# Expert stages of a three-block transformer: an extra weight buffer, and two buffers instead of four for gathered rows

## The chip, the core and the metric

The kernel runs on one core of one Trainium2 chip. The metric is the device time of one launch in microseconds; lower is better. The core has a matrix engine (PE), a vector engine (DVE), a scalar engine (ACT), a general engine (POOL, which here issues gathers and scatters) and a queue engine (SP, which here issues the weight loads). Each engine works through its own list of instructions in order and waits on semaphores. Sixteen DMA engines move data for all of the queues together.

## The reference

A long program for one sequence of 1024 tokens of width 1024 (batch 1, fp32): a first block with a dense MLP, then two layers of a second block, each of which ends in a mixture of experts. The change is in those two expert stages, which compute this:

```python
def ec_moe(h, w_router, w_gate, w_up, w_down):
    b, s, d = h.shape
    cap = EC_FACTOR * s // N_EXPERTS                  # 2 * 1024 // 16 = 128
    logits = jnp.einsum('bsd,de->bse', h, w_router).astype(jnp.float32)
    aff = jax.nn.softmax(logits, axis=-1)
    gates, idx = lax.top_k(aff.transpose(0, 2, 1), cap)
    xs = jax.vmap(lambda hb, ib: hb[ib])(h, idx)
    g = jnp.einsum('becd,edf->becf', xs, w_gate)
    u = jnp.einsum('becd,edf->becf', xs, w_up)
    y = jnp.einsum('becf,efd->becd', jax.nn.silu(g) * u, w_down)
    y = y * gates[..., None].astype(y.dtype)
    return jax.vmap(lambda ib, yb: jnp.zeros((s, d), yb.dtype).at[ib.reshape(-1)].add(yb.reshape(-1, d)))(idx, y)
```

Every one of 16 experts picks its 128 best tokens, gathers their rows (128 x 1024), multiplies them by two 1024 x 512 matrices and one 512 x 1024 matrix, and adds the result to the rows it came from.

## The kernel before

The whole program is one launch. Stage follows stage, with a barrier of the engines between them. An expert stage (`moe_stage`, once for each layer; stage 0 and stage 1 below) has two parts.

**The choice of tokens.** PE computes the logits, and DVE finds the 128 best tokens of each expert in 16 rounds of maximum, index and replace. The tile `lt` holds the logits on their way to a transposition, which the semaphore `lt_turned` marks as done. At the end the token numbers lie in `rows`, and `sel_in` is raised.

**The experts.** Their weights come through a ring of four slots in SBUF (`Ring`, `RING` = 4). A slot is 128 x 4096 fp32, 2 MB, and holds one matrix: gate, up or down. In memory they lie in the order g0 u0 g1 u1 d0 g2 u2 d1 g3 u3 d2 and so on: 48 loads. SP issues a load as soon as ACT has released the slot that it goes to (`Ring.feed`, `release`), which happens when PE has finished the product with the matrix in it. The first four are issued in the stage ahead. Since products are taken in three passes of a high and a low part, ACT first copies each slot into a rounded high part (`cast`, line 4365), and DVE writes the low part back into the slot (`low`, line 4459).

PE's order in the steady state is set by `body`. For the turn of expert j it is: product G of expert j+1; transposition of the first half of the rows of expert j+2 (`turn_x(j+2, 0)`, line 4309); transposition of expert j's hidden values; product U of expert j+1; transposition of the second half of the rows of j+2; product Y of expert j in two halves. ACT scales and evicts each half of Y to `y` (line 4444) and raises `y_in`.

The gathered rows lie in `xs`, which has four buffers of 128 x 1024. POOL's order is: gathers for experts 0 to 3, and then for each expert e: wait for both halves of y (`y_in`), scatter-add y into the rows of x in memory (line 4256), gather the rows of expert e+4 (line 4247), wait until the scatter has landed. Each DMA of POOL has a one-column addition ahead of it (`taker`, line 4237) that carries the wait.

`turn_x` writes both halves of an expert's rows to the same PSUM bank, `xt_ps`; the second half is written once ACT and DVE have read the first.

The last expert of each stage is treated apart (its y is not scattered by the loop). The turns are written as a loop of `TURNS` = 4 with four experts in each, the last turn unrolled (`per_turn`).

Of the kernel before, what the change touches and what calls it, by code (L numbers as in the profile page):

```python
# [6 lines left out]
F32 = mybir.dt.float32  # L7
# [81 lines left out]
class Ring:  # L89
# [3 lines left out]
    def __init__(self, nc, ctx, w_all):  # L93
# [4 lines left out]
        self.issued = self.used = self.shift = 0  # L98
        self.limit = self.total

    def skip(self, count):

        assert self.issued == self.used
        self.shift += count

# [18 lines left out]
    def feed(self, sp, upto=None):  # L124

        upto = min(self.used + RING if upto is None else upto, self.limit - self.shift)
# [6 lines left out]
        while self.issued < upto:  # L133
            g = self.issued
            turns = (upto - g) // RING
            if g % RING == 0 and g >= RING and turns > 1:
                with sp.Fori(0, turns) as i:
                    for j in range(RING):
                        sp.wait_ge(self.free, i * RING + (g + j - RING + 1))
                        sp.dma_start(self.buf[:, j, :], self.w[bass.ds(i * RING + (g + j + self.shift), 1), :, :]  # L140
                                     .rearrange("o p n -> (o p) n")).then_inc(self.ready[j], 16)
                self.issued += turns * RING
            else:
                load(g, g + self.shift, g - RING + 1 if g >= RING else None)
# [3992 lines left out]
def moe_stage(nc, m, layer, keep_last, out=None):  # L4137


    with Stage(nc, f"moe{layer}") as st:  # L4140
        NE, CAP, EJ, K4 = 16, P, 4, 4
        TURNS = NE // EJ
        first = m["ring"].take(3 * NE)
        LAST = NE - 1
        wr, wr_wide = m["wr"], st.sb("wr_wide", [P, KD, 32])
        lt, add_up = st.sb("lt", [P, S]), st.sb("add_up", [P, NE])
# [8 lines left out]
        xs = st.sb("xs", [P, EJ, D])  # L4155
# [18 lines left out]
        xs_in, add_up_in = [st.sem(f"xs_in{b}") for b in range(EJ)], st.sem("add_up_in")  # L4174
# [5 lines left out]
        if keep_last:  # L4180
            tokens, y_high, y_low, gain = last_rows(m, (first + 3 * NE - 2) % RING)
# [14 lines left out]
        def w_views(n, k):  # L4196

            high, low = w_high[n % RING], buf_r[:, (first + n) % RING, :]
            return [v.rearrange("p (k n) -> p k n", k=k) for v in (high, low)]
# [28 lines left out]
        def _(pool):  # L4228
# [13 lines left out]
            def gather(e):  # L4242

                if e >= EJ:
                    pool.wait_ge(xt_in, 2 * (e - EJ + 1) + 1)
                take_wait(e)
                pool.indirect_dma_start(xs[:, e % EJ, :], None, m["h"], bass.IndirectOffsetOnAxis(ap=rows[:, e:e + 1], axis=0))\
                    .then_inc(xs_in[e % EJ], 16)

            start(pool, y_gone)  # L4250
            for e in range(EJ):
                gather(e)
            for e in range(LAST if keep_last or out is not None else NE):
# [4 lines left out]
                if e + EJ < NE:  # L4258
                    gather(e + EJ)
# [15 lines left out]
        def _(pe):  # L4275
# [25 lines left out]
            def turn_x(i, j, half):  # L4301

                b = j % EJ
                if half == 0:
                    pe.wait_ge(xs_in[b], i * 16 + 16 * (j // EJ + 1))
                pe.wait_ge(xt_in, i * (2 * EJ) + 2 * j + half + 1)
                for k in range(4):
                    kk = 4 * half + k
                    ins = pe.transpose(TP[:, k, :], xs[:, b, kk * P:(kk + 1) * P], ids[:])
                ins.then_inc(xt_done, 1)  # L4310

            def product(i, j, what, done, n):
# [5 lines left out]
                w = w_views(n, KD)  # L4318
# [5 lines left out]
            for half in range(2):  # L4324
                turn_x(0, 0, half)
# [6 lines left out]
            def body(i, more):  # L4332

                for j in range(EJ):
                    nxt, after = more or j + 1 < EJ, more or j + 2 < EJ
                    if nxt:
                        product(i, j + 1, G, g_done, 3 * j + 2)
# [7 lines left out]
                    if nxt:  # L4345
                        product(i, j + 1, U, u_done, 3 * j + 3)
# [3 lines left out]
                    w = w_views(n, K4)  # L4350
# [8 lines left out]
            per_turn(pe, TURNS, body)  # L4359

        @block.scalar
        def _(act):
            def cast(i, n):
                m["ring"].wait(act, first + n, i, SLOTS)
                act.activation(w_high[n % RING], buf[:, (first + n) % RING, :], ACT.Copy).then_inc(w_cast, 1)  # L4365
# [15 lines left out]
            def take_x(i, j, half):  # L4381
                n = 2 * j + half
                act.wait_ge(xt_done, i * (2 * EJ) + n + 1)
                act.activation(x_high[:, j % 2, 4 * half:4 * half + 4, :], TP[:, :, :], ACT.Copy).then_inc(xt_cast, 1)
# [442 lines left out]
```

## Time and profile before

| | us |
|---|---|
| device time, median of 3 runs | 3892.43 |
| lowest and highest of the 3 | 3886.58, 3893.5 |
| span of the profiled execution | 3884.4 |
| PE busy | 3578.4 (92%) |
| DVE busy | 2522.3 (65%) |
| ACT busy | 1854.0 (48%) |
| POOL busy | 255.5 (7%) |

The profile is one execution. Its own device time is not given, only the span from its first to its last instruction, which is 8.0 us under the median; what lies around the span is launch and end. Shares are means over the whole program, most of which the change does not touch. Stage 0 of the experts runs from about 2367 us to 2748 us of the span, stage 1 from about 3470 us to its end. Busy time of PE overlaps itself, as matmuls are pipelined: the distance of two starts tells more than a duration. "Issue" as a releaser means that no wait is seen.

### The profile page before, as it was taken

The page shows a single profiled execution, that of the slowest core. Times are in us where ns is not written, and L with a number is a line of the kernel's source. Part 1 is how long each engine was busy: PE and PEld are TensorE (multiplying, and loading weights), DVE is VectorE, ACT ScalarE, POOL GpSimd, SP SyncE. Part 2 cuts the span into 40 slices and gives each one's busy share as a digit, 9 for nine tenths or more (in the row PEclk, how much of TensorE's full clock was granted, in tenths as well). Part 3 has the DMA queues.
Part 4 walks back from the last instruction along what each step waited for, and adds up shares of the span by engine and source line. Part 5 has one row for each costly group of instructions (what it writes and reads, how often), then busy time and mean ns, then how long its engine had stood idle before and what let it go on. Part 6 is the DMA issues. An engine that isn't in the chain of part 4 may idle for free. (4 is left out here: it accounts for less than half of the span.)

```text
span 3884.4 us, 57831 instructions
## 1 busy us (share of the span) xinstructions
PE 3578.4 (92%) x23078; PEld 2954.4 (76%) x23078; DVE 2522.3 (65%) x3931; ACT 1854.0 (48%) x2531; POOL 255.5 (7%) x178
## 2 busy tenths in 40 slices
PE   7999999999999999999999995999888999976996
PEld 5778888777777888877997784777787877765774
DVE  4477673498767667666325645778665766547776
ACT  4224432287334444443215742677436766533775
POOL 0000000000000000000000000233000000002342
PEclk9999999999999999999999997999899999998998
DMA  5011225532513337752413232899623130135998
GB/s 208 28 50 60 87 71 189 187 121 85 182 60 139 149 141 287 261 207 89 145 45 131 62 141 104 329 365 368 200 52 117 37 131 29 48 133 207 366 366 283
DMA packets 229433, 607.63 MB, mean 156 GB/s; under 512 B 30456, under 2 KB 130600, under 8 KB 211136
## 3 DMA queue, kind: packets, MB, share of 16 engines
q1 hardware_dynamic: 212896, 546.91, 38.4%
q0 software_dynamic: 13168, 55.16, 5.0%
q8 instruction: 173, 2.83, 0.3%
q10 hardware_dynamic: 3120, 2.10, 0.2%
q14 instruction: 76, 0.62, 0.1%
HBM read 483.38 MB, written 120.73 MB: 156 GB/s over the span
## 5 line engine op out<-in xcount | busy, mean ns | idle before, releaser
L4459 DVE TENSOR_TENSOR ring_r<-ring,oN_r 128x4096 fp32r<-128x4096 f32 x48 | 212.5, 4427 | 64.5 <-ACT oN_r L4365 64.5
L4459 DVE TENSOR_TENSOR ring_r<-ring,hT_r 128x4096 fp32r<-128x4096 f32 x48 | 212.3, 4424 | 62.1 <-ACT hT_r L4365 62.1
L4365 ACT ACTIVATE hT_r<-ring 128x4096 fp32r<-128x4096 f32 x48 | 174.0, 3630 | 73.1 <-DMA ring<-in_w_all 72.9
L4365 ACT ACTIVATE oN_r<-ring 128x4096 fp32r<-128x4096 f32 x48 | 174.1, 3630 | 68.0 <-DMA ring<-in_w_all 67.2
L171 PE MATMUL scans_G<-ring_r 128*128 128x512 f32 x512 | 204.6, 400 | 0.0
L1433 DVE CUSTOM_DVE_ANT_0 oN<-heads_scores,heads_table 128x1024 f32<-128x1024 f32 x128 | 156.1, 1220 | 42.5 <-issue 42.5
L173 PE MATMUL scans_G<-ring_r 128*128 128x512 f32 x448 | 175.1, 391 | 0.0
L172 PE MATMUL scans_G<-hT_r,ring_r 128*128 128x512 f32 x448 | 175.0, 391 | 0.0
L4237 POOL TENSOR_TENSOR moe_taker<-moe_zero 128x1 f32<-128x1 f32 x64 | 136.5, 2133 | 433.7 <-ACT moe_y L4444 394.0
L1388 ACT ACTIVATE oN<-oN,heads_nm 128x1024 f32<-128x1024 f32 x128 | 146.7, 1146 | 23.4 <-DVE heads_nm L1433 20.2
L172 PE MATMUL mlp_ps<-mlp_room_r,ring_r 128*128 128x512 f32 x384 | 150.4, 392 | 0.0
L1351 PE MATMUL heads_turned<-identity,oN 128*128 128x128 f32 x1024 | 140.6, 280 | 2.6 <-ACT oN L1384 1.5
L1351 PEld LDWEIGHTS heads_turned<-identity,oN 128*128 128x128 f32 x1024 | 110.0, 141 | 37.5 <-issue 29.6
L171 PE MATMUL even_gemm_acc<-even_gemm_w_high,ring_r 128*128 128x384 f32 x384 | 133.0, 346 | 3.7 <-DVE ring_r L704 3.7
L1384 ACT ACTIVATE oN<-heads_turned 128x512 f32<-128x512 f32 x128 | 76.3, 596 | 111.6 <-PE heads_turned L1351 111.4
L173 PE MATMUL even_gemm_acc<-even_gemm_w_high,hT_r 128*128 128x384 f32 x384 | 129.3, 337 | 0.0
L1372 PE MATMUL heads_outs<-oN 128*64 128x128 f32 x2048 | 125.9, 276 | 0.1
L1442 DVE COPY oN<-heads_turned 128x512 f32<-128x512 f32 x128 | 88.0, 688 | 50.0 <-PE heads_turned L1351 50.0
L1372 PEld LDWEIGHTS heads_outs<-oN 128*64 128x64 f32 x2048 | 110.5, 137 | 10.8 <-issue 10.8
L171 PEld LDWEIGHTS scans_G<-ring_r 128*128 128x128 f32 x512 | 96.8, 189 | 22.8 <-DVE ring_r L3934 0.2
L2921 ACT ACTIVATE mlp_room<-mlp_room 128x1024 f32<-128x1024 f32 (+1 forms) x40 | 35.6, 889 | 160.9 <-DVE mlp_room L3131 81.2
L171 PE MATMUL mlp_ps<-hT_r,ring_r 128*128 128x512 f32 x256 | 101.1, 395 | 7.5 <-DVE ring_r L3106 4.6
(805 smaller groups left out, 10523.0 us busy)
## 6 DMA issues: line engine op xcount, KB each, us to landing
ring<-in_w_all SPq DMA_DIRECT2D x110, 2048.0 KB, 19.1
hidden_operands<-mlp_room SPq DMA_DIRECT2D x56, 512.0 KB, 2.6
ring<-in_w_mlp SPq DMA_DIRECT2D x38, 512.0 KB, 5.5
ring<-in_w_mlp SPq DMA_DIRECT2D x8, 2048.0 KB, 8.1
ring<-in_w_all SPq DMA_DIRECT2D x12, 1024.0 KB, 6.4
branch_gates<-scans_stg SPq DMA_DIRECT2D x48, 256.0 KB, 2.0
merge_raw<-branch_gates SPq DMA_DIRECT2D x16, 768.0 KB, 5.1
ring<-hidden_operands SPq DMA_DIRECT2D x22, 512.0 KB, 3.5
```

Of the source, the lines that this page charges most:

```text
L171: pe.matmul(out, lh, rh, start=start, stop=False)
L172: pe.matmul(out, lh, rl, start=False, stop=False)
L173: return pe.matmul(out, ll, rh, start=False, stop=stop)
L1351: ins = pe.transpose(TP[:, half, k, :], sc[:, u % 3, kb * P:(kb + 1) * P], m["ident"][:])
L1372: ins = pe.matmul(OR[64 * hd:64 * hd + 64, g % 2, o:o + P], vv, pT[:, (2 * w + hd) % 3, kb, :], start=kb == 0, stop=kb == NT - 1)
L1384: act.activation(pT[:, u % 3, 0:4, :], TP[:, 0, :, :], ACT.Copy).then_inc(ev_act, 1)
L1388: act.activation(sc[:, u % 3, :], sc[:, u % 3, :], ACT.Exp, bias=nm[:, u % 4:u % 4 + 1], scale=-1.0, accum_out=rs[:, u % 8:u % 8 + 1]).the ...
L1433: dve.tensor_tensor_reduce(out=sc[:, u % 3, :], in0=SA[:, 2 * (u % 2):2 * (u % 2) + 2, :].rearrange("p a n -> p (a n)"), in1=table[:], sca ...
L1442: dve.tensor_copy(pT[:, u % 3, 4:8, :], TP[:, 1, :, :]).then_inc(ev_dve, 1)
L4237: pool.tensor_tensor(taker[:, n:n + 1], zero[:], zero[:], ALU.add)
L4365: act.activation(w_high[n % RING], buf[:, (first + n) % RING, :], ACT.Copy).then_inc(w_cast, 1)
L4459: dve.tensor_tensor(buf_r[:, b, :], buf[:, b, :], w_high[n % RING].bitcast(F32), ALU.subtract)\
```

## The change

- The fifth matrix of a stage, d0, no longer goes through the ring. It has a buffer of its own, `extra` (one slot, in whose first quarter `lt` now lies), and SP issues its load once `lt_turned` is raised, before it goes on to feed the ring. The ring then carries 47 loads, and each from g2 on goes to the slot ahead of the one that it went to.
- `xs` has two buffers (`XB`), not four. POOL issues three gathers ahead of its loop (the third waits until the rows of expert 0 are turned), and in its loop gathers for expert e+3, behind the scatter-add of expert e.
- The second half of expert 0's rows is transposed into `at_ps`, a bank that is free then, not into `xt_ps`.
- The first turn of the loop is unrolled as well, since it reads `extra` (`turns_of` in place of `per_turn`).

```diff
+    def leave_out(self, at):
+        assert self.issued <= at
+        self.left_out.append(at)
+        return self.row(at) - 1
+    def row(self, g):
+        return g + self.shift + sum(g >= at for at in self.left_out)
...
-        TURNS = NE // EJ
-        first = m["ring"].take(3 * NE)
+        TURNS, XB, EXTRA = NE // EJ, 2, 4
+        first = m["ring"].take(3 * NE - 1)
+        extra_row = m["ring"].leave_out(first + EXTRA)
...
-        xs = st.sb("xs", [P, EJ, D])
+        extra, extra_r = twin_buffer(nc, st.ctx, f"moe{layer}_extra", [P, SLOT])
+        lt = extra[:, 0:S]
+        xs = st.sb("xs", [P, XB, D])
...
+        def in_ring(n, head):
+            return first + n if head and n < EXTRA else first + n - 1
+        def raw(n, head):
+            return extra[:, :] if head and n == EXTRA else buf[:, in_ring(n, head) % RING, :]
...
+        def turns_of(eng, body):
+            body(0, True, True)
+            with eng.Fori(1, TURNS - 1) as i:
+                body(i, True, False)
+            body(TURNS - 1, False, False)
...
+            sp.wait_ge(lt_turned, 1)
+            sp.dma_start(extra[:, :], m["w_all"][extra_row, :, :]).then_inc(extra_in, 16)
             m["ring"].feed(sp)
...
             def gather(e):
-                if e >= EJ:
-                    pool.wait_ge(xt_in, 2 * (e - EJ + 1) + 1)
+                if e >= XB:
+                    pool.wait_ge(xt_in, 2 * (e - XB + 1) + 1)
...
-            for e in range(EJ):
+            for e in range(XB + 1):
                 gather(e)
             for e in range(LAST if keep_last or out is not None else NE):
                 pool.wait_ge(y_in, 2 * (e + 1) + 2)
                 take_wait(NE + e)
                 pool.indirect_dma_start(m["x1"], bass.IndirectOffsetOnAxis(ap=rows[:, e:e + 1], axis=0), y[:, e % 2, :],
                                         None, compute_op=ALU.add).then_inc(added, 16)
-                if e + EJ < NE:
-                    gather(e + EJ)
+                if e + XB + 1 < NE:
+                    gather(e + XB + 1)
                 pool.wait_ge(added, 16 * (e + 1))
...
-            for half in range(2):
-                turn_x(0, 0, half)
+            turn_x(0, 0, 0)
+            turn_x(0, 0, 1, AP_)
             product(0, 0, G, g_done, 0)
...
-                        if half:
+                        if half and not (head and j == 0):
                             m["ring"].release(act)
```

POOL's list in stage 0, from its first gather (`moe0_xs` are the gathered rows, `x_rows` the rows that the scatters add to). Before:

```order
L4247 DMA moe0_xs<-h_rows,moe0_rows 128x1024
L4237 TENSOR_TENSOR moe0_taker<-moe0_zero 128x1
L4247 DMA moe0_xs<-h_rows,moe0_rows 128x1024
L4237 TENSOR_TENSOR moe0_taker<-moe0_zero 128x1
L4247 DMA moe0_xs<-h_rows,moe0_rows 128x1024
L4237 TENSOR_TENSOR moe0_taker<-moe0_zero 128x1
L4247 DMA moe0_xs<-h_rows,moe0_rows 128x1024
L4237 TENSOR_TENSOR moe0_taker<-moe0_zero 128x1
L4256 DMA x_rows<-moe0_y,moe0_rows 1024x1024
L4237 TENSOR_TENSOR moe0_taker<-moe0_zero 128x1
L4247 DMA moe0_xs<-h_rows,moe0_rows 128x1024
```

And the same place of POOL's list in the changed kernel:

```order
L4280 DMA moe0_xs<-h_rows,moe0_rows 128x1024
L4270 TENSOR_TENSOR moe0_taker<-moe0_zero 128x1
L4280 DMA moe0_xs<-h_rows,moe0_rows 128x1024
L4270 TENSOR_TENSOR moe0_taker<-moe0_zero 128x1
L4280 DMA moe0_xs<-h_rows,moe0_rows 128x1024
L4270 TENSOR_TENSOR moe0_taker<-moe0_zero 128x1
L4289 DMA x_rows<-moe0_y,moe0_rows 1024x1024
L4270 TENSOR_TENSOR moe0_taker<-moe0_zero 128x1
L4280 DMA moe0_xs<-h_rows,moe0_rows 128x1024
```

The gather behind the scatter of expert 0 was the fifth, for expert 4, and is now the fourth, for expert 3; so it goes on, one expert less ahead at every place.

SP's list at the start of stage 0 (the engine that issues the weight loads). Before:

```order
L4204 DMA moe0_token_ids<-in_alibi 128x1024
L131 DMA ring<-in_w_all 128x4096
L137 UNCONDITIONAL_BRANCH
L137 ISA
L140 ISA
L140 DMA ring<-in_w_all 128x4096
```

And in the changed kernel:

```order
L4235 DMA moe0_token_ids<-in_alibi 128x1024
L4237 DMA moe0_extra<-in_w_all 128x4096
L142 DMA ring<-in_w_all 128x4096
L148 UNCONDITIONAL_BRANCH
L148 ISA
L151 ISA
L151 DMA ring<-in_w_all 128x4096
```

One load came in ahead of the first that waits for a released slot; that one was d0 and is now g2.

## Rows read from the trace of the kernel before

**Rows 1.** Engines in stretches of expert stage 0: length, busy us (count), clock, DMA.

```profile
core 0: us, PE busy (x) PEld busy (x) DVE busy (x) ACT busy (x) POOL busy (x), PEclk, DMA share, GB/s
2367.00:2420.00 53.00, 11.52 (x63) 6.14 (x64) 43.73 (x106) 17.29 (x9) 0.09 (x1) 0.53 0.08 32
2441.00:2461.00 20.00, 18.37 (x95) 15.41 (x94) 14.21 (x9) 12.69 (x8) 0.00 (x0) 1.00 0.77 281
2461.00:2481.00 20.00, 19.88 (x94) 16.21 (x93) 16.29 (x8) 13.62 (x10) 9.83 (x4) 1.00 1.00 377
...
2701.00:2721.00 20.00, 19.77 (x92) 15.73 (x91) 16.36 (x8) 14.75 (x12) 4.87 (x2) 1.00 1.00 365
```

**Rows 2.** Timeline of POOL, stage 0: start, us, engine, line, operation, idle before it.

```profile
2463.51 2.86 POOL L4237 TENSOR_TENSOR moe_taker<-moe_zero 128x1 f32<-128x1 f32 x1 [37.48 <-ACT moe_y L4444]
...
2468.55 5.12 POOL L4247 DMA_INDIRECT moe_xs<-h_rows,moe_rows  x1 [0.16 <-issue]
2483.69 3.28 POOL L4237 TENSOR_TENSOR moe_taker<-moe_zero 128x1 f32<-128x1 f32 x1 [10.02 <-ACT moe_y L4444]
...
2493.19 0.98 POOL L4247 DMA_INDIRECT moe_xs<-h_rows,moe_rows  x1 [0.16 <-issue]
...
2503.74 3.28 POOL L4237 TENSOR_TENSOR moe_taker<-moe_zero 128x1 f32<-128x1 f32 x1 [9.57 <-ACT moe_y L4444]
...
2509.13 0.98 POOL L4247 DMA_INDIRECT moe_xs<-h_rows,moe_rows  x1 [0.15 <-issue]
...
2721.50 3.28 POOL L4237 TENSOR_TENSOR moe_taker<-moe_zero 128x1 f32<-128x1 f32 x1 [14.22 <-ACT moe_y L4444]
```

**Rows 3.** Timeline of POOL, stage 1: the same two places.

```profile
3567.84 3.12 POOL L4237 TENSOR_TENSOR moe_taker<-moe_zero 128x1 f32<-128x1 f32 x1 [38.94 <-ACT moe_y L4444]
...
3828.85 3.28 POOL L4237 TENSOR_TENSOR moe_taker<-moe_zero 128x1 f32<-128x1 f32 x1 [15.27 <-ACT moe_y L4444]
```

**Rows 4.** Timeline of PE, stage 0: transposes of gathered rows, first product.

```profile
2427.40 0.66 PE L4309 MATMUL moe_xt_ps<-identity,moe_xs 128*128 128x128 f32 x4 [1.41 <-DVE moe_x_low L4517]
...
2429.51 0.47 PE L171 MATMUL moe_g_ps<-oN_r,moe_x_high 128*128 128x512 f32 x1 [1.46 <-issue]
...
2450.17 0.60 PE L4309 MATMUL moe_xt_ps<-identity,moe_xs 128*128 128x128 f32 x4
...
2467.89 0.60 PE L4309 MATMUL moe_xt_ps<-identity,moe_xs 128*128 128x128 f32 x4
```

**Rows 5.** The third of those turns, timeline of PE.

```profile
2486.02 0.60 PE L4309 MATMUL moe_xt_ps<-identity,moe_xs 128*128 128x128 f32 x4
```

**Rows 6.** Line 4247, the gathers, over the whole span: us from issue to landing.

```profile
L4247 POOL DMA_INDIRECT moe_xs<-h_rows,moe_rows x32: 953/984/5196, 2421.0 to 3792.4; - x32
DMA to landing us min/median/max: 6.0/14.9/20.3
```

**Rows 7.** Line 4247, one gather at 2425.1 us, ahead of the weight stream.

```profile
DMA to landing us min/median/max: 6.1/6.1/6.1
```

**Rows 8.** Line 4247, one gather at 2588.7 us, within the weight stream.

```profile
DMA to landing us min/median/max: 10.9/10.9/10.9
```

**Rows 9.** Waits of PE, 2420 to 2760 us: us in total, times, longest.

```profile
PE moe_xt_ps L4309 <- DMA moe_xs<-h_rows,moe_rows: 8.5, 4, 2.7
```

**Rows 10.** Timeline of SP, stage 0: the load of d0.

```profile
2435.32 0.33 SPq L131 DMA_DIRECT2D ring<-in_w_all  x1
```

**Rows 11.** Timeline of ACT: the cast of d0.

```profile
2443.34 3.62 ACT L4365 ACTIVATE oN_r<-ring 128x4096 fp32r<-128x4096 f32 x1 [1.09 <-DMA ring<-in_w_all]
```

**Rows 12.** Short stretches: engines, granted clock, DMA share, GB/s.

```profile
2419.00:2420.00 1.00, 1.00 (x6) 1.00 (x6) 0.66 (x5) 0.00 (x0) 0.09 (x1) 0.50 0.00 0
...
2423.00:2424.00 1.00, 1.00 (x7) 1.00 (x7) 0.00 (x0) 0.00 (x0) 0.84 (x3) 0.60 0.78 238
...
2746.00:2748.00 2.00, 0.00 (x0) 0.00 (x0) 0.75 (x1) 0.32 (x1) 0.00 (x0) 1.00 1.01 397
2748.00:2750.00 2.00, 1.32 (x3) 1.16 (x4) 0.01 (x1) 1.34 (x1) 0.00 (x0) 0.52 0.99 326
```

More of the change, by code:

```diff
@@ L134, in feed @@
             g = self.issued
-            turns = (upto - g) // RING
+            turns = (min([upto] + [at for at in self.left_out if at > g]) - g) // RING
             if g % RING == 0 and g >= RING and turns > 1:
@@ L143, in feed @@
             else:
-                load(g, g + self.shift, g - RING + 1 if g >= RING else None)
+                load(g, self.row(g), g - RING + 1 if g >= RING else None)
                 self.issued += 1
@@ L4180, in moe_stage @@
         if keep_last:
-            tokens, y_high, y_low, gain = last_rows(m, (first + 3 * NE - 2) % RING)
+            tokens, y_high, y_low, gain = last_rows(m, (first + 3 * NE - 3) % RING)
             token_ids, mark, ids_in = st.sb("token_ids", [P, S]), st.sb("mark", [P, 1]), st.sem("ids_in")
@@ L4194, in final_tile, with low_of, w_views @@
             return m["oN"][:, t, :] if t < NT else xs[:, 0, :]
-        def w_views(n, k):
-            high, low = w_high[n % RING], buf_r[:, (first + n) % RING, :]
-            return [v.rearrange("p (k n) -> p k n", k=k) for v in (high, low)]
+        def in_ring(n, head):
+            return first + n if head and n < EXTRA else first + n - 1
+        def raw(n, head):
+            return extra[:, :] if head and n == EXTRA else buf[:, in_ring(n, head) % RING, :]
+        def low_of(n, head):
+            return extra_r[:, :] if head and n == EXTRA else buf_r[:, in_ring(n, head) % RING, :]
+        def w_views(n, k, head):
+            return [v.rearrange("p (k n) -> p k n", k=k) for v in (w_high[n % RING], low_of(n, head))]
+        def turns_of(eng, body):
[3 more added lines that the diff above has]
+            body(TURNS - 1, False, False)
         @block.sync
@@ L4358, in body, with cast @@
                         ins.then_inc(y_done, 1)
-            per_turn(pe, TURNS, body)
+            turns_of(pe, body)
         @block.scalar
         def _(act):
-            def cast(i, n):
-                m["ring"].wait(act, first + n, i, SLOTS)
-                act.activation(w_high[n % RING], buf[:, (first + n) % RING, :], ACT.Copy).then_inc(w_cast, 1)
+            def cast(i, n, head=True):
+                if head and n == EXTRA:
+                    act.wait_ge(extra_in, 16)
+                else:
+                    m["ring"].wait(act, in_ring(n, head), i, SLOTS)
+                act.activation(w_high[n % RING], raw(n, head), ACT.Copy).then_inc(w_cast, 1)
             cast(0, 0)
@@ L4407, in up @@
                 m["ring"].release(act)
-            for half in range(2):
-                take_x(0, 0, half)
+            take_x(0, 0, 0)
+            take_x(0, 0, 1, AP_)
             gate(0, 0)
@@ L4525, in gated @@
                 dve.nop().then_inc(gu_free, 1)
-            for half in range(2):
-                low_x(0, 0, half)
+            low_x(0, 0, 0)
+            low_x(0, 0, 1, AP_)
             low(0, 1)
@@ L4534, in _, with body @@
             low_x(0, 1, 1)
-            def body(i, more):
+            def body(i, more, head):
                 for j in range(EJ):
```

68 lines of the change are left out of this document (35 added, 33 removed).

## Prediction, made before the changed kernel ran

> **What bounds the kernel now.** I read the expert stages by stretches first [rows 1]. While the tokens are chosen, the DMA engines stand still (share 0.08 from 2367 to 2420 us). In the first 20 us of the weight stream they are busy to 0.77, and from 2461 us to 2721 us to 1.00, at 365 to 377 GB/s. PE is busy to 90% and more there too, so two resources stand close together, and a fifth matrix loaded in the idle time looks like a load saved.
>
> Then I read POOL's timeline, since the change moves its gathers. Each time it begins its work for expert e when ACT has evicted y: at 2463.51 for expert 0 and at 2721.50 for expert 13, which is 257.99 us in 13 turns, 19.85 us a turn [rows 2]. In stage 1 it is 3567.84 to 3828.85, 261.01 us, 20.08 us a turn [rows 3]. The gather for expert e+4 is issued behind the scatter: at 2468.55, 2493.19 and 2509.13, that is 5.04, 9.50 and 5.39 us after POOL began [rows 2]. The long case is a one-column addition that waits while DVE writes a low part. Of the 24 gathers in the two loops 18 are like the short cases and 6 like the long one.
>
> PE turns the rows of expert 2 at 2450.17, of expert 3 at 2467.89 [rows 4] and of expert 4 at 2486.02 [rows 5]. So the gather for expert 4, issued at 2468.55, has 17.5 us to land. It lands in 6.0 to 20.3 us, 14.9 in the median [rows 6]; alone on the engines one took 6.1 [rows 7], and the quickest whose landing is known within the stream 10.9 [rows 8]. Even now PE waits 4 times for such a gather in stage 0, 8.5 us in all, at most 2.7 [rows 9]. This is the fact that decides: the four buffers have no slack to give.
>
> **The change part by part.** *The gathers.* POOL now gathers for expert e+3 where it gathered for e+4. The place in POOL's list is the same, behind y of expert e and its scatter, but the rows are wanted one turn of PE earlier. On the trace of before the gather issued at 2468.55 would be that for expert 3, and PE wants those rows at 2467.89 [rows 2, 4]: they are wanted before the gather is issued. PE works in order, so behind that wait stand the transposition of the hidden values, product U, and product Y, on whose eviction POOL waits for its next gather. That closes a circle: POOL begins, gather issued, gather landed, PE turns the rows, U, Y, eviction, POOL begins. Nothing in it overlaps, so its sum is the length of a turn:
>
> - From PE's turn of the rows to POOL's beginning: 2450.17 to 2463.51, 13.3 us, and in the next turn 2467.89 to 2483.69, 15.8 us, in which ACT also stood waiting for a weight [rows 2, 4]. With the weights long landed, the first applies. But PE will have stood still for some 10 us before it. At the end of stage 0 the clock was still at its full level (2.4 GHz) while PE stood still from 2746 to 2748, and at 0.52 from 2748 on; and at the start of the stage PE, busy from 2419 on, ran at 0.50 (1.2 GHz) and rose only at 2423 to 2424 [rows 12]. Four microseconds at half speed do two microseconds' work: 2.0 us on top, 15.3. Bounds 13.3 and 17.8 (15.8 + 2.0).
> - From POOL's beginning to the issue of the gather: bounds 5.0 and 9.5, and I take 5.4, as in three turns of four.
> - From issue to landing: bounds 6.0 and 14.9. Now at least two weight loads are always in flight. In the slower turn the DMA engines have 19.85 us of work in over 30 us; when the gather is issued, about one load and the scatter are in flight. I take 10.9, the quickest within the stream [rows 8].
>
> The sum is 15.3 + 5.4 + 10.9 = 31.6 us a turn. The waits hit experts 3 to 15, 13 turns a stage, 26 in all: 26 x 31.6 = 821.6 us, where there were 257.99 + 261.01 = 519.0. That costs **302.6 us**.
>
> Where row and rule differ: a gather of 512 KB took 6.1 us with nothing else than the gathers ahead of it [rows 7]. The Trainium skill (DMA: Bandwidth & Descriptors, "Anatomy of one DMA — SWDGE (gpsimd) path") gives a DMA from this engine 2.0 us plus its bytes at 436 GB/s, which is an estimated 3.2 us here; a turn would be 23.9 us and the cost 102 us. The same page ("Queues, rings and completion order") has each DMA engine take turns between its queues a packet at a time, so a gather beside one load would get about half of the engine; no row shows that apart.
>
> *The load of d0 in idle time.* Issued at 2435.32 [rows 10], d0 was waited for by ACT until 2443.34 [rows 11]: 8.0 us alone. Now it lands in the idle stretch. At 377 GB/s, 2 MB are 5.6 us of the saturated stream, and the one gather more that falls into the stream gives back 512 KB, 1.4 us. So it is worth between 0 and 4.2 us a stage if the stream is the bound. With turns of 31.6 us against 19.85 us of DMA work it isn't any more, and I take 0. SP's new wait on `lt_turned` delays nothing, as SP's next load waits for a released slot till 2435.32 anyhow.
>
> *Two banks for the first rows.* PE waited 1.41 us before the second half of expert 0's rows, since DVE had to read the first out of the same bank; the first product started at 2429.51 [rows 4]. That wait goes, and ACT and DVE take the second half straight behind the first. Bounds 0 and 1.4; I take 1.4 in each stage, 2.8 us off.
>
> *The unrolled turn* issues the same instructions; I take 0. The last two experts of a stage have no gather to wait for and cost what they do now.
>
> In sum +302.6 - 2.8 = +299.8 us. The profiled span of 3884.4 us becomes 3884.4 + 299.8 = 4184.2, and with the 8.0 us by which the median exceeds it, **4192 us**.
>
> **The rivals.**
> - *The gathers land as slowly as now* (14.9 us), because a load that fills a just released slot always falls beside them. For it: U and Y release a slot each just ahead of the gather. Against it: the load on the engines falls by a third. The turn is 35.6 us, the cost 406.6, the time 3892.4 + 406.6 - 2.8 = 4296 us.
> - *The gathers land as fast as with idle engines*, and the clock doesn't fall: 13.3 + 5.0 + 6.1 = 24.4 us a turn, 26 x 24.4 - 519 = +115, 4005 us. For it: ring loads may all have landed by then. Against it: no gather in the stream was seen below 10.9 us, with the scatter just ahead of it in the same queue. (By the Trainium skill's figure above it would be 3992 us.)
> - *PE stays at its lower clock all through.* The first term at most doubles, to 26.6 us: 26.6 + 5.4 + 6.1 to 10.9 is 38.1 to 42.9 us a turn, 4361 to 4486 us. Against it: the clock rose within some 4 us of busy time [rows 12].
> - *Faster.* If the gathers were no wait at all, the stream would stay the bound and end 4.2 us earlier, and the banks give 1.4: 2 x 5.6 = 11.2 us off, 3881 us. It decides at the gather's landing: within some 4.4 us of POOL's beginning (2463.51 to 2467.89) it is hidden; the issue alone takes 5.0. A case of this side is left only if I have misread which turn wants which rows.
> - *The change doesn't do what it says*: d0 lands early but the ring gets no lead, since Y of expert 0 now releases no slot. That is already in my 0, and would alone be within 0.2%.
>
> **How the numbers follow.** Forecast 0.62; slow landings 0.18; fast landings 0.08; cold clock 0.06; faster 0.03; the rest 0.03. All but the fourth of the named rivals and a part of the rest are slower. Around the forecast a microsecond more or less a turn is 26 us. The range reaches from turns of 26.5 us (4059 us) to 37.6 us (4348 us): it takes in the slow landings, and leaves out the fast ones, the cold clock and the faster case, 0.17 together. All bounds at once would be 24.3 us and 42.2 us a turn, 4002 and 4468 us; that all three terms lie at one end together I leave out. Differences under 0.2% (8 us) can't be told from no change here. Faster 0.03, same 0.01, slower 0.96.
>
> **What would show it.** In the waits of PE, `moe_xt_ps` waiting for the DMA `moe_xs<-h_rows` should grow from 8.5 us to some 120 to 170 us in each stage, 13 times, about 10 to 13 us each. POOL should begin every 31.6 us. The share of the DMA engines in the stretches should fall from 1.00 to about 0.6 to 0.7, and the granted clock to 0.5 for part of each turn. ACT should hardly wait for weights any more. The cast of d0 should wait for no DMA, and 1.4 us should be gone at the start of each stage. Everything outside the expert stages should stay. I am wrong if PE's wait for rows stays as small as now, and my sizes are wrong if the gather lands in 6 or in 15 us, not in 11.

## The result, and the profile of the changed kernel

| | before | changed |
|---|---|---|
| device time, median of 5 runs, us | 3889.4 | 4199.67 |
| lowest and highest, us | 3886.58, 3893.5 | 4195.76, 4203.75 |
| span of the profiled execution, us | 3884.4 | 4197.1 |

The changed kernel is slower: ratio 1.0795, 95% interval [1.0782, 1.0809]. The forecast was 4192 us. The spans differ by 312.7 us.

First the timeline of POOL in stage 0 of the changed kernel: start, duration, engine, line, operation, idle time before it and what ended it.

```profile
2463.39 2.41 POOL L4270 TENSOR_TENSOR moe_taker<-moe_zero 128x1 f32<-128x1 f32 x1 [24.45 <-ACT moe_y L4481]
...
2467.01 4.32 POOL L4270 TENSOR_TENSOR moe_taker<-moe_zero 128x1 f32<-128x1 f32 x1
2471.48 1.00 POOL L4280 DMA_INDIRECT moe_xs<-h_rows,moe_rows  x1 [0.16 <-issue]
2494.27 2.27 POOL L4270 TENSOR_TENSOR moe_taker<-moe_zero 128x1 f32<-128x1 f32 x1 [21.79 <-ACT moe_y L4481]
2496.70 1.58 POOL L4289 DMA_INDIRECT x_rows<-moe_y,moe_rows  x1 [0.15 <-issue]
...
2498.67 0.99 POOL L4280 DMA_INDIRECT moe_xs<-h_rows,moe_rows  x1 [0.16 <-issue]
2525.95 2.26 POOL L4270 TENSOR_TENSOR moe_taker<-moe_zero 128x1 f32<-128x1 f32 x1 [26.29 <-ACT moe_y L4481]
```

POOL begins for expert 0 where it did before (2463.39, before 2463.51 in [rows 2]), and then every 32 us: it is at expert 13 at 2879.73, so 416.34 us for 13 turns, 32.03 us each. Stage 1 runs from 3724.53 to 4140.49, 32.00 us a turn. Against [rows 2, 3] that is 158.35 and 154.95 us more, 313.3 in all: the whole difference of the spans lies in these 26 turns.

Then the timeline of PE, the turns of rows of experts 2, 3 and 4 (they answer to [rows 4, 5]):

```profile
2450.14 0.60 PE L4343 MATMUL moe_xt_ps<-identity,moe_xs 128*128 128x128 f32 x4
...
2478.26 1.12 PE L4343 MATMUL moe_xt_ps<-identity,moe_xs 128*128 128x128 f32 x4 [10.25 <-DMA moe_xs<-h_rows,moe_rows]
...
2510.80 1.11 PE L4343 MATMUL moe_xt_ps<-identity,moe_xs 128*128 128x128 f32 x4 [11.99 <-DMA moe_xs<-h_rows,moe_rows]
```

PE stood from 2468.0 on (10.25 us before 2478.26), 3.5 us before its gather was even issued at 2471.48. The waits of PE from 2410 to 2960 us, against [rows 9]:

```profile
PE moe_xt_ps L4343 <- DMA moe_xs<-h_rows,moe_rows: 155.4, 13, 12.5
```

On the page the same wait is the largest idle time that PE has, and the transfer stands first of the names in the chain that ended last:

```profile
DMA moe_xs<-h_rows,moe_rows 4%; POOL moe_taker L4270 1%; PE moe_u_ps L182 1%; PE moe_u_ps L183 1%; PE moe_u_ps L184 1%; PE moe_y_ps L184 1%; PE moe_y_ps L182 1%; PE moe_y_ps L183 1%; PE moe_xt_ps L4343 1%; POOL x_rows L4289 0%; DVE ring_r L4495 0%; DVE moe_idx L4527 0%; PE moe_at_ps L4377 0%; DVE moe_work L4529 0%; DVE moe_vals L4526 0%
...
L4343 PE MATMUL moe_xt_ps<-identity,moe_xs 128*128 128x128 f32 x248 | 50.6, 340 | 311.6 <-DMA moe_xs<-h_rows,moe_rows 310.8
```

The line of the gathers over the span (against [rows 6]) shows that half of them land 12.1 us or more after issue:

```profile
L4280 POOL DMA_INDIRECT moe_xs<-h_rows,moe_rows x32: 976/986/4975, 2422.3 to 4113.1; - x32
...
DMA to landing us min/median/max: 4.4/12.1/13.3
```

And the stretches of the changed kernel, with the columns of [rows 1]. The last and longest, 2530 to 2690, answers to the saturated stream there; the short ones go through one stall of PE, which ends at 2510.80:

```profile
core 0: us, PE busy (x) PEld busy (x) DVE busy (x) ACT busy (x) POOL busy (x), PEclk, DMA share, GB/s
...
2498.00:2500.00 2.00, 0.81 (x4) 0.35 (x2) 0.90 (x1) 1.54 (x2) 1.50 (x3) 1.00 1.02 434
2500.00:2502.00 2.00, 0.00 (x0) 0.00 (x0) 2.00 (x1) 0.00 (x0) 0.00 (x0) 0.71 0.92 127
2502.00:2510.00 8.00, 0.00 (x0) 0.00 (x0) 1.52 (x1) 0.00 (x0) 0.00 (x0) 0.50 0.99 367
2510.00:2512.00 2.00, 1.20 (x6) 1.20 (x7) 0.00 (x0) 0.04 (x1) 0.00 (x0) 0.50 0.03 10
2512.00:2514.00 2.00, 2.00 (x8) 1.71 (x7) 1.25 (x2) 1.75 (x3) 0.00 (x0) 0.50 0.00 0
2514.00:2516.00 2.00, 2.00 (x9) 1.61 (x8) 0.13 (x1) 2.00 (x1) 0.00 (x0) 0.87 0.00 0
2516.00:2518.00 2.00, 2.00 (x10) 1.69 (x9) 1.04 (x1) 0.92 (x1) 0.00 (x0) 1.00 0.03 8
2530.00:2690.00 160.00, 100.26 (x421) 82.10 (x420) 79.75 (x35) 70.20 (x46) 25.10 (x21) 0.80 0.66 229
```

Read with PE's timeline: PE stands from 2498.8, and the clock is at 0.71 in 2500 to 2502 and at 0.50 (1.2 GHz) from 2502. PE starts again at 2510.80, and the clock is back at 1.00 from 2516. The DMA engines, at share 1.00 in this place before, are at 0.66 over many turns: busy while PE stands, and idle (0.00 to 0.03) from 2510 to 2518, when PE has started again. ACT's waits for ring loads, 68.7 us of a stage before, are down to 19.9.

### The profile page after: what moved, and what is told of

It is laid out like the page before. It is cut to its first block and busy times, and to the rows that moved or that the text cites. A ratio compares the mean times of both kernels' runs of the same rounds, so it can differ in the third digit from the quotient of the medians.

```text
span 4197.1 us, 57651 instructions
## 1 busy us (share of the span) xinstructions
PE 3612.6 (86%) x23078; PEld 2992.9 (71%) x23078; DVE 2527.7 (60%) x3931; ACT 1857.8 (44%) x2531; POOL 202.3 (5%) x178
## 5 line engine op out<-in xcount | busy, mean ns | idle before, releaser
L4343 PE MATMUL moe_xt_ps<-identity,moe_xs 128*128 128x128 f32 x248 | 50.6, 340 | 311.6 <-DMA moe_xs<-h_rows,moe_rows 310.8
L4343 PEld LDWEIGHTS moe_xt_ps<-identity,moe_xs 128*128 128x128 f32 x248 | 36.3, 172 | 327.2 <-DMA moe_xs<-h_rows,moe_rows 321.8
L4495 DVE TENSOR_TENSOR ring_r<-ring,oN_r 128x4096 fp32r<-128x4096 f32 x46 | 203.5, 4425 | 99.4 <-ACT oN_r L4402 99.4
L4421 ACT ACTIVATE moe_x_high<-moe_xt_ps 128x512 fp32r<-128x512 f32 x62 | 37.1, 599 | 485.1 <-PE moe_xt_ps L4343 485.1
L4553 DVE TENSOR_TENSOR moe_x_low<-moe_xt_ps,moe_x_high 128x512 fp32r<-128x512 f32 x62 | 42.9, 691 | 258.6 <-ACT moe_x_high L4421 252.9
L4270 POOL TENSOR_TENSOR moe_taker<-moe_zero 128x1 f32<-128x1 f32 x64 | 101.0, 1578 | 798.4 <-ACT moe_y L4481 760.1
L1362 PEld LDWEIGHTS heads_turned<-identity,oN 128*128 128x128 f32 x1024 | 109.5, 140 | 37.5 <-issue 29.7
L1383 PEld LDWEIGHTS heads_outs<-oN 128*64 128x64 f32 x2048 | 110.5, 137 | 10.8 <-issue 10.8
```

Source lines behind the costliest of these rows:

```text
L1362: ins = pe.transpose(TP[:, half, k, :], sc[:, u % 3, kb * P:(kb + 1) * P], m["ident"][:])
L1383: ins = pe.matmul(OR[64 * hd:64 * hd + 64, g % 2, o:o + P], vv, pT[:, (2 * w + hd) % 3, kb, :], start=kb == 0, stop=kb == NT - 1)
L4270: pool.tensor_tensor(taker[:, n:n + 1], zero[:], zero[:], ALU.add)
L4343: ins = pe.transpose(to[:, k, :], xs[:, b, kk * P:(kk + 1) * P], ids[:])
L4495: dve.tensor_tensor(low_of(n, head), raw(n, head), w_high[n % RING].bitcast(F32), ALU.subtract)\
```

## The experiments

My theory after the result: the place of the gather in POOL's list (behind y of expert e, for expert e+3) closes the circle of the prediction, and nothing else of the change matters for the loss. The rivals: that two buffers instead of four matter in themselves; that the load of `extra` disturbs something; and, within the circle, that weight loads make the landing slow, or that the clock costs nothing. All ratios are against the kernel before on the same chip.

### What makes the loss: the place or the buffers

The kernel before, with the gather of the changed kernel: one expert less ahead, four buffers kept, no `extra`.

```diff
-            for e in range(EJ):
+            for e in range(EJ - 1):
                 gather(e)
...
-                if e + EJ < NE:
-                    gather(e + EJ)
+                if e + EJ - 1 < NE:
+                    gather(e + EJ - 1)
```

> The kernel before with its four buffers, its ring and its one bank, but gathering for expert e+3 behind the scatter of expert e, as the change does; nothing else. Theory (the place of the gather in POOL's list makes the whole loss): turns of 32 us, PE waiting 13 times a stage for gathered rows, about 310 us in all, 4195 to 4210 us. Rival (the two buffers, that is a gather waiting for a buffer to come free, make the loss): no change, 3889 us. Rival (the extra buffer with the ring's new lead upsets the stream of weights): no change either, 3889 us.

Measured: 4212.38 us, ratio 1.0825 [1.0805, 1.0845]. PE's wait for the rows (stage 0) is that of the changed kernel:

```profile
PE moe_xt_ps L4309 <- DMA moe_xs<-h_rows,moe_rows: 160.0, 13, 13.1
```

So the place of the gather alone makes the loss, with four buffers there and without the extra matrix. (The time is 2 us above the expected range, and the loss 320.7 us where the changed kernel loses 310.3; no run takes these 10 us apart.) The other way round, the changed kernel with its two buffers, but each gather issued as soon as its buffer is free. That moves it ahead of the wait for y, and makes it the gather for expert e+4 again, not e+3:

```diff
-            for e in range(XB + 1):
+            for e in range(XB + 2):
                 gather(e)
             for e in range(LAST if keep_last or out is not None else NE):
+                if e + XB + 2 < NE:
+                    gather(e + XB + 2)
                 pool.wait_ge(y_in, 2 * (e + 1) + 2)
...
-                if e + XB + 1 < NE:
-                    gather(e + XB + 1)
```

> The changed kernel (two buffers, extra weight buffer, two banks) with one thing moved: in the loop the gather for expert e+4 stands ahead of POOL's wait for y of expert e, since its buffer is free once the rows of expert e+2 are turned, which PE does ahead of product Y of expert e. Theory (the loss is the place of the gather, not the number of buffers): the 310 us go, DMA engines at 1.00 again, and what the other two parts are worth shows: 2.6 us for the banks, 0 to 8.4 us for the load of d0 in idle time: 3878 to 3887 us. Rival (two buffers are too few, whatever the place): PE goes on waiting for rows, above 4000 us.

Measured: 3885.55 us, ratio 0.9984 [0.9975, 0.9993]; a second time 3884.77 us, 0.9981 [0.9971, 0.9991]. All of the 310 us are back. PE waits for no gather any more; the longest of its waits in the stage are

```profile
PE moe_xt_ps L4328 <- DVE moe_best L4534: 37.5, 1, 37.5
PE moe_xt_ps L4343 <- DVE moe_x_low L4553: 7.5, 5, 2.4
```

Two buffers are enough if POOL issues when they come free. What neither two nor four can bear is a gather for expert e+3 that waits behind y of expert e and its scatter.

### The parts that were meant to help

The two banks alone, in the kernel before (`turn_x(0, 0, 1, AP_)` and its readers, as in the change):

> The kernel before with the two banks for the rows of expert 0 alone. Theory: 1.3 us less from the first gather to the first product in each stage (as in the trace of the changed kernel), 3886.8 us if it reaches the end. Rival: the weight stream is the bound and starts when the first product is done, so the whole of it moves as well and the gain stays; or the gain is taken up behind, and it is 3889.4 us.

Measured: 3888.16 us, 0.9984 [0.9975, 0.9993], that is 3 to 10 us less than the kernel before. Then the early gathers with two buffers in the kernel before, without `extra` and with one bank (first), and the same with two banks (second):

> The kernel before with two buffers for gathered rows and the gathers as early as in the second run, but no extra weight buffer and one bank. Theory: as many rows ahead as before and issued some 6 us earlier, the stream of weights is the bound, so 3880 to 3890 us. The second run against this one is what the load of d0 and the banks give together: 2.6 us if the lead of the ring is worth nothing, 11 us if a load is saved in each stage.

Measured: 3886.68 us, 0.9987 [0.9978, 0.9996].

> The kernel before with two buffers, early gathers and the two banks, but without the extra weight buffer: the next run less the extra buffer, and nothing else. In the second run the DMA engines stood at 0.32 from 2463 to 2468 us, when the ring has no fifth release to fill. Theory (the ring's lead is idled away there): equal to the next run within 0.1%, 3884 to 3887 us. Rival (one load of 2 MB saved in each stage): 8 to 11 us slower than the next run.

Measured: 3883.72 us, 0.9977 [0.9968, 0.9987], the fastest of all. Its partner in the same series, which differs by having `extra`, is the repeat of the early gathers:

> The second run once more, beside the one above: the changed kernel with the gathers for expert e+4 ahead of the wait for y. 3885.6 us, and faster than the kernel before by 0.1 to 0.2%.

It took 3884.77 us, 1.1 us more. So no gain from a matrix loaded in the idle time shows here, even where the stream is the bound again: the 8 to 11 us of the rival are out, while by the two intervals a gain of up to some 4 us is not. The stretches say where the lead of the ring goes. First the kernel before, then early gathers with `extra` (the first of its two series), then the partner with early gathers and two banks but without `extra`:

```profile
2456.00:2463.00 7.00, 7.00 (x34) 5.77 (x34) 6.40 (x4) 5.06 (x4) 0.00 (x0) 1.00 0.91 339
2463.00:2468.00 5.00, 5.00 (x25) 4.09 (x24) 3.32 (x1) 3.73 (x2) 4.33 (x3) 1.00 0.96 344
2468.00:2474.00 6.00, 6.00 (x33) 5.09 (x32) 5.62 (x3) 5.11 (x5) 5.50 (x3) 1.00 1.03 341
```

```profile
2456.00:2463.00 7.00, 7.00 (x34) 5.80 (x33) 6.19 (x4) 5.32 (x4) 0.39 (x1) 1.00 0.92 344
2463.00:2468.00 5.00, 5.00 (x24) 4.14 (x23) 3.89 (x2) 4.21 (x2) 4.86 (x2) 1.00 0.32 134
2468.00:2474.00 6.00, 6.00 (x32) 5.04 (x32) 5.59 (x3) 4.75 (x4) 5.81 (x3) 1.00 0.78 246
```

```profile
2463.00:2468.00 5.00, 5.00 (x25) 4.10 (x24) 3.54 (x1) 3.88 (x2) 4.38 (x2) 1.00 0.97 364
2468.00:2474.00 6.00, 6.00 (x32) 5.09 (x31) 5.62 (x3) 4.02 (x5) 0.37 (x1) 1.00 0.99 345
```

With `extra` the DMA engines are idle for 4.7 us more from 2463 to 2474 than before (5 x 0.64 + 6 x 0.25), near the 5.6 us at which I had put the load of d0. Without it they stay at 0.97 and 0.99, and the time is the same, so the idle time comes with `extra` and takes its lead away. PE is busy to 100% in all three. That the idle time falls there because product Y of expert 0, which now reads `extra`, releases no ring slot for SP to fill, is my reading of the code and of these rows.

### What the gather's 12 us are

The prediction took 10.9 us for a gather with about one weight load and the scatter in flight. Three kernels leave the weight loads as they are. The first issues the gather ahead of the scatter at the same place, behind the same wait for y:

```diff
                 pool.wait_ge(y_in, 2 * (e + 1) + 2)
+                if e + XB + 1 < NE:
+                    gather(e + XB + 1)
                 take_wait(NE + e)
...
-                if e + XB + 1 < NE:
-                    gather(e + XB + 1)
```

> The changed kernel with the gather for expert e+3 ahead of the scatter of expert e, still behind the wait for y of e. Its turns are 32.0 us: 15.5 from the turned rows to POOL's beginning, 4.4 to the gather's issue, 12.1 to its landing. Theory: the gather is issued at 2.4 us, and its landing is shortened as well, since the scatter's bytes are behind it and not ahead: to 9 or 10 us. Turns of 27 to 28 us, 4070 to 4100 us. Rival: only the loads of weights lengthen the landing; it stays at 12.1, turns of 30.0 us, 4148 us.

Measured: 3986.81 us, 1.0248 [1.0218, 1.0277]. The expectation missed: turns of 23.3 us ((2769.34 - 2466.44) / 13), not 27 to 28. One gather of it, then PE's waits and the landings:

```profile
2513.24 2.28 POOL L4270 TENSOR_TENSOR moe_taker<-moe_zero 128x1 f32<-128x1 f32 x1 [19.49 <-ACT moe_y L4481]
2515.66 0.98 POOL L4280 DMA_INDIRECT moe_xs<-h_rows,moe_rows  x1
```

```profile
PE moe_xt_ps L4343 <- DMA moe_xs<-h_rows,moe_rows: 49.1, 13, 5.0
```

```profile
DMA to landing us min/median/max: 4.2/5.8/11.6
```

POOL issues the gather 2.4 us after it began, not 4.4, and it lands in 5.8 us, not in 12.1. The second kernel puts nothing ahead of the gather at all: the scatter-adds of the loop are left out (its output lacks them).

```diff
-                pool.indirect_dma_start(m["x1"], bass.IndirectOffsetOnAxis(ap=rows[:, e:e + 1], axis=0), y[:, e % 2, :],
-                                        None, compute_op=ALU.add).then_inc(added, 16)
+                pool.nop().then_inc(added, 16)
```

> The changed kernel with the scatter-adds of the loop left out (the sums of the experts but the last are missing from the output; everything else is computed). It prices the scatter in the circle. Theory: issue at about 3.2 us and landing at 8 to 9 us with only weight loads beside it: turns of 27 us, 4070 us, about as much as the run that only moves the scatter behind. Rival: the loads alone make the 12.1 us: turns of 30.8 us, 4168 us.

Measured: 3966.63 us, 1.0196 [1.015, 1.0241], some 100 us under the expectation (4070), which had the landing too long. PE's waits and the landings:

```profile
PE moe_xt_ps L4342 <- DMA moe_xs<-h_rows,moe_rows: 50.9, 13, 4.7
```

```profile
DMA to landing us min/median/max: 4.2/5.7/10.4
```

The gather takes 5.8 us with the scatter behind it, 5.7 without it, 12.1 with the scatter ahead, each time beside weight loads. So some 6.3 of the 12.1 us come with the scatter ahead in POOL's own queue. Beside the gather itself the weight loads cost little: the first gather of the changed kernel, with nothing ahead of it and the DMA engines idle, is its quickest, 4.4 us, so they add some 1.4. (The 6.1 us of [rows 7] had other gathers just ahead.)

But the loads make the scatter long, and the gather waits behind it. At expert 0 of the changed kernel the scatter is issued at 2465.96, when the DMA engines stand idle. These are that stretch, the landing of that scatter, the landings of the 13 scatters from 2490 to 2890 us, and the landing of the gather issued at 2471.48, 5.5 us behind the quick scatter:

```profile
2466.00:2468.00 2.00, 2.00 (x9) 1.32 (x8) 1.14 (x1) 0.82 (x1) 2.00 (x2) 1.00 0.00 0
```

```profile
DMA to landing us min/median/max: 6.2/6.2/6.2
```

```profile
DMA to landing us min/median/max: 10.6/12.1/13.3
```

```profile
DMA to landing us min/median/max: 6.7/6.7/6.7
```

A scatter started on idle engines lands in 6.2 us, one within the loads in 12.1. No run has the scatter ahead of the gather and no weight loads, so how much of the 6.3 us is the scatter's own, and how much the loads beside it, stays open. All this holds for these turns, in which the DMA engines have idle time. In the kernel with early gathers, where they are busy to 0.99 to 1.02 again and the gather has no scatter just ahead, it lands 10.0 us after issue:

```profile
DMA to landing us min/median/max: 4.3/10.0/13.2
```

By these medians I put the 14.9 us of the kernel before [rows 6] at some 4 us more for the full stream (10.0 less 5.8) and some 5 for the scatter ahead (14.9 less 10.0), an estimate, as the kernels also differ in when they issue. By the Trainium skill (DMA: Bandwidth & Descriptors, "Two DMAs through the same engine are not ordered") descriptors of one queue on one DMA engine start in order, and with that the trace agrees: the gather lands 5.8 us after issue ahead of the scatter and 12.1 behind it.

The third issues the gather between the two old places, behind the landing of the scatter of expert e-1 and ahead of the wait for y of expert e:

```diff
+                if e + XB + 1 < NE:
+                    gather(e + XB + 1)
                 pool.wait_ge(y_in, 2 * (e + 1) + 2)
...
-                if e + XB + 1 < NE:
-                    gather(e + XB + 1)
```

> The changed kernel, two buffers, gather for expert e+3, but ahead of the wait for y of expert e (so behind the landing of the scatter of e-1). It lies between the change and the second run: POOL issues it some 16.5 us after it began for e-1, it lands 12 to 15 us later, and the rows are wanted some 25 us after that beginning in an undisturbed turn. Theory (circle over POOL): from one beginning to the next but one 16.5 + 13 + 15 = 45 us, 22.5 us a turn, 26 x 22.5 - 519 = 66 us over the kernel before: 3955 us (3920 to 3990). Rival (any gather less than four ahead costs the full circle): 4200 us. Rival (anything ahead of the wait for y is early enough): 3886 us.

Measured: 3921.25 us, 1.0079 [1.005, 1.0108], turns of 21.7 us, and PE's waits

```profile
PE moe_xt_ps L4343 <- DMA moe_xs<-h_rows,moe_rows: 29.1, 6, 12.0
```

That is at the low end of the expected range (3920 to 3990). The time follows the time of issue in steps: behind the scatter 4200 us, ahead of it 3987, ahead of the wait for y 3921, and as soon as the buffer is free, which is one expert more ahead, 3885.

### What the clock costs in the circle

In the changed kernel PE gets work for the time in which it would stand (three kernels, with 160, 85 and 48 as count), to see whether the granted clock then stays up:

```diff
                     if after:
+                        pe.wait_ge(at_in, i * EJ + (j + 1))
+                        keep_busy(pe, m, AP_[:, 0, :], 85)
                         turn_x(i, j + 2, 0)
```

> The changed kernel with 160 small matmuls into a free bank ahead of PE's wait for gathered rows, in each of the 14 bodies that turn rows. They fill some 9 of the 12 us of waiting. Theory (2 us of each turn are PE at 1.2 GHz after it stood still): the granted clock stays up, the first term falls from 15.5 to about 13.5 us, turns of 30.0 us, 4148 us. Rival: the clock is no part of it, since the eviction of y is paced by ACT and DVE: 4200 us, or more if the filler delays the rows.

Measured: 4836.38 us, 1.2431 [1.2395, 1.2468], turns of 53.4 us. I had mis-sized the filler, so it delayed PE, and this run says nothing on the clock. The second try, still sized wrongly:

> The seventh run with 85 small matmuls instead of 160 ahead of PE's wait for rows: one takes 0.125 us at the full clock (twelve took 1.50 us), not 0.056 as I had reckoned, so that 160 of them outlasted the wait. 85 last 10.6 us, of some 12 of waiting. Theory (PE at 1.2 GHz after standing still costs 2 us a turn): turns of 30 us, about 4148 us. Rival (the clock is not on the circle): 4200 us as with the changed kernel.

Measured: 4367.47 us, 1.1223 [1.1207, 1.124]. The timeline of PE shows why: one call is two instructions, and 85 of them take 19.15 us, 0.225 us each:

```profile
2486.49 19.15 PE L191 MATMUL moe_at_ps<-identity 128*128 128x128 f32 x170
2505.47 0.60 PE L4343 MATMUL moe_xt_ps<-identity,moe_xs 128*128 128x128 f32 x4
```

The time is of no use, but one term is: PE turns the rows at 2505.47 at the full clock and POOL begins at 2518.75, 13.3 us later. The third has the right size:

> The changed kernel with 48 calls of `keep_busy` in each turn, where PE waits for the gathered rows (the output is untouched, PE only works where it would stand). With 85 calls their 170 instructions lasted 19.15 us, so one call takes 0.225 us at the full clock and 48 take 10.8 us: less than the 12.0 us for which PE stands there in the changed kernel. If the clock is part of the circle, as the 2.0 us of my first term say, PE stays at 1.00, the first term falls from 15.5 to the 13.3 us measured with 85 calls, a turn from 32.0 to 29.8 us, and the kernel by 26 x 2.2 = 57 us, to about 4143 us: PE does more work and the kernel is faster. Rival: the clock costs nothing on the circle, as some other step (DVE, ACT) sets the 15.5 us; then turns stay at 32.0 and the time at about 4200 us. If the work itself delays PE, it is above 4200 us.

Measured: 4168.68 us, 1.0723 [1.0703, 1.0744]; 31 us less than the changed kernel, though PE has more to do. Timeline of PE, then of POOL, then the stretch that had a granted clock of 0.80 in the changed kernel:

```profile
2511.72 10.88 PE L191 MATMUL moe_at_ps<-identity 128*128 128x128 f32 x96
2523.45 0.66 PE L4343 MATMUL moe_xt_ps<-identity,moe_xs 128*128 128x128 f32 x4 [0.84 <-DMA moe_xs<-h_rows,moe_rows]
```

```profile
2507.33 2.28 POOL L4270 TENSOR_TENSOR moe_taker<-moe_zero 128x1 f32<-128x1 f32 x1 [20.71 <-ACT moe_y L4483]
...
2511.74 0.99 POOL L4280 DMA_INDIRECT moe_xs<-h_rows,moe_rows  x1 [0.16 <-issue]
2536.84 2.28 POOL L4270 TENSOR_TENSOR moe_taker<-moe_zero 128x1 f32<-128x1 f32 x1 [24.11 <-ACT moe_y L4483]
```

```profile
2530.00:2690.00 160.00, 153.91 (x951) 136.43 (x948) 87.96 (x39) 79.34 (x50) 37.23 (x23) 1.00 0.69 251
```

From the rows turned to POOL's beginning it is now 2523.45 to 2536.84, 13.4 us, against 15.2 in the turn of the changed kernel shown above (2510.80 to 2525.95); in the mean of the 13 turns it is 13.4 against 15.5. A turn is 29.7 us ((2863.43 - 2477.52) / 13), as the clock theory had it (29.8). My expectation of 4143 us missed since I forgot that the filler also runs ahead of y of expert 0, where PE waits for nothing: POOL begins there 51.84 us after the issue of the first gather (2425.68 to 2477.52), where it was 41.06 (2422.33 to 2463.39), 10.8 us more; in stage 1 it is 10.4 more. The 26 turns are 60 us shorter together, which leaves 39 us off. The spans differ by 33.9 us, as the gathers of stage 0 also begin 3.3 us later and small rests add 1.5, and the medians by 31. So the clock's share in a turn is some 2 us, shown by keeping it up: the granted clock is 1.00 all through.

## Why the prediction was right, and where it was not

**The circle.** That PE would want each gather's rows before it is issued, and that the turn would then be a sum of three terms with nothing beside them, is what the trace shows, in 26 turns and with 13 waits a stage. The three-ahead kernel shows it without the rest of the change.

**The three terms**, in the turn from 2494.27 to 2525.95 and over the 13 turns of stage 0:

| us | predicted | that turn | mean of stage 0 |
|---|---|---|---|
| rows turned to POOL's beginning | 15.3 | 15.2 | 15.5 |
| POOL's beginning to the gather's issue | 5.4 | 4.4 | 4.7 |
| issue to landing | 10.9 | 12.1 | 11.8 |
| a turn | 31.6 | 31.7 | 32.0 |

- First term: 0.2 us short, and its 2.0 us for the clock was right in size (15.5 less the 13.4 with the fillers is 2.1). I took them from a rise of the clock within 4 us of busy time. In that trace PE was busy from 2418 on, 5 us before the rise; here the clock is back at 1.00 some 5 us after PE's restart.
- Second term: 0.7 us a turn too large in the mean, and in 12 of the 13 turns of stage 0 it is 4.4 us, below my lower bound of 5.0. I took the rows of the saturated kernel, where the first addition takes 3.28 us [rows 2]; here it takes 2.27, as POOL begins when DVE is already halfway through its low part. The long form (8.1 us) is left once a stage, at expert 0.
- Third term: **this is the step that failed.** "When the gather is issued, about one load and the scatter are in flight. I take 10.9" was 0.9 us too small in the mean (1.2 in the median). It named both transfers and priced neither. The scatter ahead in the same queue is what makes the gather slow (12.1 against 5.8 us with the order turned round), while a load beside the gather adds some 1.4 us; how far loads act through the scatter is open. The price was near because the row it was taken from had a scatter ahead as well, which I said only among the rivals. How little I knew of the shares shows in my expectation for the kernel with the gather first (27 to 28 us a turn), which was 4 us off.
- The second and third misses have opposite signs. They cancel in part, and the turn came out 0.4 us short, 26 x 0.4 = 10 us: that is the difference of the terms' sum, 302.6 against 313.3. That the misses nearly cancel is luck.
- So is a part of the last step. The span was forecast at 4184.2 us and is 4197.1, 12.9 us more. I then added 8.0 us, the distance of a median from the span of one execution. In the changed kernel the profiled execution took 4199.2 us for its span of 4197.1, only 2.1 us more. That hid 5 us, so that 4192 is only 7.5 us short of 4199.67.

**The load of d0 at nothing** was right, for the changed kernel. ACT casts it without a wait for its DMA (the timeline of ACT shows no idle time before the cast, where [rows 11] have 1.09 us), and no time came of it:

```profile
2442.15 3.62 ACT L4402 ACTIVATE oN_r<-moe_extra 128x4096 fp32r<-128x4096 f32 x1
```

I held that it would be worth up to 4.2 us a stage if the stream were the bound; the pair with and without `extra` shows nothing of that (1.1 us the wrong way, within the intervals), since the ring's engines stood idle for about as long a little later.

**The two banks.** 1.4 us a stage were predicted. From the issue of the first gather to the first product it was 8.52 us (2420.99 to 2429.51) and is 7.21 (2422.33 to 2429.54): 1.3 us gained. But this stage began its gathers 1.3 us later than before, so nothing of it shows at 2463.39. Alone in the kernel before, the banks gave 3 to 10 us by the interval, and the 2.8 lie at its lower end.

**The rivals.** Fast landings was the nearest miss in mechanism: about 6 us is what a gather takes in turns of this kind when no scatter is ahead of it. With the gather put first, 4005 us was its figure and 3987 were measured, though the clock, which this rival left high, fell there in part (0.90 granted from 2530 to 2690), and the gather was issued 2.4 us after POOL began, not 5.0. The 3992 us in brackets beside it stand on the forecast's first two terms, not on this rival's. Slow landings (14.9 us) did not come: in turns of 32 us the stream is not full, and the gather landed in 12.1. PE's clock rose again within 5.2 us of the restart (2510.80 to 2516), and the first term stayed at 15.5 us in the mean, so the case of a cold clock all through had nothing for it. "Faster" needed gathers that are no wait, and the early gathers show that this case existed with the gather further up in POOL's list and one expert more ahead: 3885 us, where I had worked out 3881.

**What would show it** held: DMA share 0.66 (0.6 to 0.7 predicted), PE's waits 155.4 us (120 to 170), 13 times, at most 12.5 us.

## What to carry to other kernels

Before a prefetch is made shorter by one step, set the time at which its transfer is issued beside the time at which its rows are wanted, in the trace of the kernel as it is: where the first is the later, the steps between become a closed circle, and its length is the sum of terms that can each be read. Where buffers are to be fewer, issue the transfer from the event that frees its buffer, ahead of waits for later work, and ahead of other transfers of the same queue. And a load moved into idle time saves nothing where the queue that should use the lead has nothing to issue a little later: here its engines then stood idle for about as long as the load takes.

## What the runs showed of the hardware

- A gather of 512 KB behind a scatter-add of the same size in POOL's queue landed 12.1 us after its issue in the median; ahead of it, 5.8 us, with weight loads beside it in both; alone on idle engines, 4.4 us. The scatter-add itself took 12.1 us within the weight loads and 6.2 us when it was issued to idle engines.
- A one-column addition of POOL, which adds 128 numbers, took 4.32 us (2467.01 to 2471.33 in the changed kernel) while DVE wrote a low part from 2466.86 to 2471.28, as DVE's timeline has it:

```profile
2466.86 4.42 DVE L4495 TENSOR_TENSOR ring_r<-ring,hT_r 128x4096 fp32r<-128x4096 f32 x1 [1.11 <-ACT hT_r L4402]
```

The same addition at 2497.76 met none and took 0.76 us. The Trainium skill (SBUF — State Buffer, "Terms") has DVE and POOL share one pair of ports that is held for a whole instruction, while the other engine stands; the ends of the two instructions agree to 0.05 us.
- More work on PE made the kernel faster: 48 filler calls a turn kept the granted clock at 1.00 through the wait (0.80 from 2530 to 2690 without them) and took 31 us off.
